# Pooling group's products: three passes over high and low parts in the place of full fp32

### What does this kernel compute?

```python
n = rmsnorm(h, ln1_g); proj = n @ w_in            # columns: pool | LRU | gate
# pooling group: 4 blocks of 128 channels, windows 2, 4, 8, 16
cs = cumsum(ug, axis=1)
d = (cs - lag) / minimum(pos, w) - ug             # window mean less the value itself
y_pool = einsum('bsgc,gcd->bsgd', d, pool_w) * pool_scale
# recurrent group
h = associative_scan(a, sqrt(1 - a*a) * (i * xc))
y_lru = h * gelu(u_gate)
h = x + concat(rmsnorm(y_pool), rmsnorm(y_lru)) @ w_out
out = rmsnorm(h + (silu(n2 @ w_gate) * (n2 @ w_up)) @ w_down)
```

### What does the change do?

The four pool products are done by `three_pass`. For this ScalarE casts the pool weights once (`pw_hi`) and each window result (`pd_hi`), and GpSimd subtracts to get `pw_lo` and `pd_lo`. `pw_lo` takes the place of the weights and `pd_lo` that of the window result; `pd_hi` lies where `t2b` of the recurrence lies (148.25 KiB), one buffer for all four blocks. The semaphores of two sets of down-projection loads are merged, and their waits count to 32.

```diff
+        pw_hi, pw_lo = at("pw_hi", 200.5, [P, GT, P], F32R), at("pw_lo", 188.25, [P, GT, P], F32R)
+        pd_hi = at("pd_hi", 148.25, [P, S], F32R)
+        pd_lo = [at(f"pd_lo{s}", 120 + 4 * s, [P, S], F32R) for s in range(2)]
...
-        dn_in = {bk: sem(f"dn_in{bk[0]}_{bk[1]}") for bk in DN_ORDER}
+        dn_in = {bk: sem(f"dn_in{bk[0]}_{bk[1]}") for bk in DN_ORDER if bk[0] != "12"}
+        for k in range(NP):
+            dn_in["12", k] = dn_in["22", k]
...
 (GpSimd, for each block c)
+                if c == 2:
+                    pool.wait_ge(pw_hi_ok, 1)
+                    pool.tensor_tensor(pw_lo[:], pool_ws[:], f32(pw_hi[:]), ALU.subtract).then_inc(pw_lo_ok, 1)
+                p = c - POOL0 - 1
+                if 0 <= p < GT:
+                    pool.wait_ge(pd_hi_ok, p + 1)
+                    pool.tensor_tensor(pd_lo[p % 2][:], xc[p % 2][:], f32(pd_hi[:]), ALU.subtract).then_inc(pd_lo_ok, 1)
...
 (ScalarE)
+            act.wait_ge(small_in, 16 * 5)
+            act.wait_ge(rb_ok, 1)
+            act.copy(pw_hi[:], pool_ws[:]).then_inc(pw_hi_ok, 1)
+
+            def pool_hi(p):
+                act.wait_ge(d_ok, p + 1)
+                if p == 0:
+                    act.wait_ge(scan_ok, GT)
+                else:
+                    act.wait_ge(poolmm_ok, 2 * p)
+                act.copy(pd_hi[:], xc[p % 2][:]).then_inc(pd_hi_ok, 1)
...
+                if 1 <= c - POOL0 - 1 < GT:
+                    pool_hi(c - POOL0 - 1)
...
                 evacuate(c, 1)
+                if c == POOL0 + 1:
+                    pool_hi(0)
                 if c + 2 < NC_IN:
                     split_w(c + 2)
...
 (TensorE)
             def pool_product(p):
-                pe.wait_ge(d_ok, p + 1)
+                pe.wait_ge(pw_lo_ok, 1)
+                pe.wait_ge(pd_lo_ok, p + 1)
...
-                    pe.matmul(pg[w % 2][:], pool_ws[:, p], xc[p % 2][:, half(i)], start=True, stop=True)\
+                    three_pass(pg[w % 2][:], [(pw_hi[:, p], pw_lo[:, p], pd_hi[:, half(i)], pd_lo[p % 2][:, half(i)])])\
                         .then_inc(poolmm_ok, 1)
```

More of the change, by code:

```diff
@@ L224, in hymba_pool_rglru_block @@
         psq_ok = sem("psq_ok")
+        pw_hi_ok, pw_lo_ok, pd_hi_ok, pd_lo_ok = (sem(n) for n in ("pw_hi_ok", "pw_lo_ok", "pd_hi_ok", "pd_lo_ok"))
         lsq_ok = sem("lsq_ok")
@@ L986, in split_dn @@
                 if pr in ("M1", "M2", "M3"):
-                    act.wait_ge(dn_in[D_BLOCK[pr], k], 16)
+                    act.wait_ge(dn_in[D_BLOCK[pr], k], 32 if pr == "M3" else 16)
                 else:
@@ L1494, in down_sum @@
                 if name == "T3":
-                    dve.wait_ge(dn_in["22", k], 16)
-                    dve.wait_ge(dn_in["12", k], 16)
+                    dve.wait_ge(dn_in["22", k], 32)
                     dve.tensor_tensor(b12, b22, b12, ALU.subtract).then_inc(dsum_ok, 1)
```

### What does the profiler show before the change?

The page is one execution under the profiler, slowest core; times in us unless marked ns, Lnnn a source line. Parts: engine busy times, 40 slices in busy tenths (PEclk is TensorE's granted clock), DMA queues, the critical chain, the costliest instruction groups (busy, mean ns, idle before and its releaser), DMA issues.

```text
span 923.8 us, 10968 instructions
## 1 busy us (share of the span) xinstructions
PE 898.2 (97%) x3955; PEld 732.8 (79%) x3955; DVE 617.0 (67%) x822; ACT 388.5 (42%) x645; POOL 317.3 (34%) x227
## 2 busy tenths in 40 slices
PE   5989999999999999999999999999999999999996
PEld 4766777888888788888888888888888888888885
DVE  5568887546478865655665656656566986687766
ACT  5657623443365533323332323332334444444455
POOL 3023424364143655546555454545551000000000
PEclk9999999999999999999999999999999999999999
DMA  9011110203202132233322323224238943333324
GB/s 319 1 46 34 34 46 23 76 17 122 61 1 70 45 126 80 92 126 92 126 79 92 130 88 126 86 85 137 81 126 295 405 154 97 97 97 98 93 89 183
DMA packets 93790, 96.43 MB, mean 104 GB/s; under 512 B 5628, under 2 KB 63528, under 8 KB 93736
## 3 DMA queue, kind: packets, MB, share of 16 engines
q1 hardware_dynamic: 83224, 76.32, 24.3%
q10 hardware_dynamic: 10512, 19.40, 6.8%
HBM read 71.33 MB, written 24.38 MB: 104 GB/s over the span
## 4 chain that ended last, share of the span: by engine, by line
PE 91%; DVE 4%; issue 2%; ACT 1%; DMA 1%; POOL 0%; DVEq 0%; ACTq 0%
PE bank L1730 23%; PE bank L1731 23%; PE bank L1732 23%; PE bank L1602 7%; PE bank L1604 6%; PE bank L1603 6%; DVE xc L1199 2%; PE bank L1619 1%; PE bank L1650 1%; PE bank L1661 1%; DVE nT_lo L1133 1%; DMA g_row<-in_ln_g 1%; DVE xc L1124 0%; PE bank L1668 0%; ACT xc L734 0%
## 5 line engine op out<-in xcount | busy, mean ns | idle before, releaser
L624 POOL TENSOR_TENSOR r_lo<-wsum_S,r_hi 128x512 fp32r<-128x512 f32 x63 | 98.8, 1568 | 125.7 <-ACT r_hi L868 125.7
L624 POOL TENSOR_TENSOR r_lo<-gu_raw,r_hi 128x512 fp32r<-128x512 f32 x84 | 116.4, 1385 | 68.0 <-ACT r_hi L868 67.9
L1730 PE MATMUL bank<-T_hi,r_lo 128*128 128x512 f32 x336 | 130.9, 390 | 0.9 <-DVE u L1457 0.9
L1732 PE MATMUL bank<-T_hi,r_hi 128*128 128x512 f32 x336 | 130.7, 389 | 0.0
L1731 PE MATMUL bank<-T_lo,r_hi 128*128 128x512 f32 x336 | 130.7, 389 | 0.0
L1730 PE MATMUL bank<-d_hi,h_lo 128*128 128x512 f32 x308 | 119.8, 389 | 0.0
L1731 PE MATMUL bank<-d_lo,h_hi 128*128 128x512 f32 x308 | 119.8, 389 | 0.0
L1732 PE MATMUL bank<-d_hi,h_hi 128*128 128x512 f32 x308 | 119.8, 389 | 0.0
L868 ACT CAST r_hi<-gu_raw 128x512 fp32r<-128x512 f32 x84 | 52.3, 622 | 131.4 <-PE bank L1732 131.4
L1730 PE MATMUL bank<-nT_hi,r_lo 128*128 128x512 f32 x252 | 98.1, 389 | 0.0
L1731 PE MATMUL bank<-nT_lo,r_hi 128*128 128x512 f32 x252 | 98.0, 389 | 0.0
(11 more groups left out here) (207 smaller groups left out, 1680.8 us busy)
## 6 DMA issues: line engine op xcount, KB each, us to landing
h_raw<-hid_ops ACTq DMA_DIRECT2D x72, 256.0 KB, 2.6
gu_raw<-in_w_ffn_gate SPq DMA_DIRECT2D x22, 512.0 KB, 3.7
gu_raw<-in_w_ffn_up SPq DMA_DIRECT2D x22, 512.0 KB, 4.8
hid_ops<-hid SPq DMA_DIRECT2D x44, 256.0 KB, 2.3
dn<-in_w_ffn_down SPq DMA_DIRECT2D x44, 256.0 KB, 10.8
hid_ops<-hsum_S SPq DMA_DIRECT2D x33, 256.0 KB, 2.6
w_raw<-in_w_in SPq DMA_DIRECT2D x12, 512.0 KB, 3.6
h<-in_x SPq DMA_DIRECT2D x8, 512.0 KB, 7.6
```

Source lines behind the costliest of these rows:

```text
L624: pool.tensor_tensor(lo_of(n)[:], a_block(f, name), f32(hi_of(n)[:]), ALU.subtract)\
L1730: pe.matmul(bank, s_lo, m_hi, start=(opens and j == 0), stop=False, skip_group_check=True)
L1732: ins = pe.matmul(bank, s_hi, m_hi, start=False, stop=(closes and j == n - 1), skip_group_check=True)
```

### How long did it take before?

| | before |
| --- | --- |
| median of 3 runs | 925.41 us (923.7 to 925.44) |
| the profiled execution's own time | 925.6 us |
| its span in the trace | 923.8 us |
| TensorE matmul busy | 898.2 us, 97% |
| VectorE busy | 617.0 us, 67% |
| ScalarE busy | 388.5 us, 42% |
| GpSimd busy | 317.3 us, 34% |
| chain that ended last, by engine | TensorE 91%, VectorE 4%, issue 2%, ScalarE 1% |

### Faster or slower?

The kernel now needs 1.3% more time.

The change makes the kernel slower: 936.7 us, the median of four runs (935.86 to 937.51), beside 924.74 us for the kernel before, a ratio of 1.0126 with a 95% interval of 1.0114 to 1.0139. The prediction was 936.0 us, 932.0 to 940.0.

What follows compares the result with a forecast made beforehand. The prediction took TensorE to bound this stretch, running input projections back to back. Its terms, +10.2 for the wait, +1.7 for the clock and -1.3 for the products, gave +10.6: 936.0 us, range 932.0 to 940.0.

Steps and rivals of the forecast that it cites:

- The wait at block 0: At block 0's pool product: the cast waits for the scan sharing its buffer, then the subtraction follows; TensorE stands about 10.2 us.
- The mis-sized term: Fourth scan of the recurrent group, ahead of block 0's cast: starts at 119.80, lasts 4.37 us, ends at 124.17.
- The clock: After TensorE's wait at block 0: a lower granted clock, as after an earlier 3.0 us wait, losing 1.7 us of work.
- The products: At the four pool products: six passes take 1.38 us instead of 1.71, saving 0.33 us a block, 1.3 us for four.
- the wait at block 3: At block 3's product: no second wait of size, up to 1 us, since VectorE catches up during the first wait.
- The step that failed: At blocks 1 to 3: the added cast and subtraction fit beside a projection of some 11 us.

### Why was the prediction right, and what it left out?

**The cause.** The kernel went from 924.7 to 936.7 us because the cast that splits a window result into its high part stands too late in ScalarE's in-order program, for block 0 also behind a scan whose buffer it takes over, and TensorE, on which most of the time hangs, stands at the product meanwhile. It stood 8.7 us at the first product (block 0) and 1.9 us at the fourth (block 3). With the same casts and subtractions, but each cast moved right behind its window result and a buffer of its own for block 0, the kernel took 927.0 us beside 925.3 before: 10 of the 12 us were gone. The three passes alone, without casts and subtractions of the window results, took 924.6 us.

**The wait at block 0** was predicted from the buffer that the high part shares with the recurrence: scan, cast, subtraction, then the product, 10.2 us. The mechanism was right and the size is 8.7 us. The mis-sized term is the scan: taken at 4.37 us from the trace before, it ran 2.29 us in the changed kernel. In the kernel before GpSimd split weights beside it (118.74 to 122.02); in the changed one that work was held back by the very cast that waited for the scan, and the scan had VectorE's full pace.

**The clock** was put at 1.7 us of lost work and measured 1.6: eight steps of TensorE after the wait took 3.41 us, where eight strides of 0.23 take 1.82, and the granted clock was 0.50 of full speed from 126 to 130 us, that is 1.2 of 2.4 GHz. The engine had stood idle for 8.7 us ahead of these steps. The Trainium skill, "TensorE: Matmul & The Clock Gate", section "What's actually happening", says that the throttled state is the default and activity releases it; by that rule, the trace agrees. That the idle time causes it is shown: with 36 matmuls of no use in the wait the clock stayed at 1.00.

**The products** were put at 1.3 us saved. Six passes took 6 x 0.23 us where the four fp32 records had taken 1.71, so the term is right at TensorE. What it is worth to the kernel is less: with the three passes alone the pool stretch (from the first projection matmul behind the last recurrent gate to the first group sum) got 0.4 us shorter, since TensorE then waited 0.4 and 0.7 us at blocks 1 and 3 for a PSUM bank that VectorE had yet to empty.

**The sum** is 8.7 + 1.9 + 1.6 - 1.3 = 10.9 us, where the spans of the two profiled executions are 10.8 us apart. Forecast was +10.6: the wait at block 0 was 1.5 us too high, and the wait at block 3, named with up to 1 us and counted as nothing, was 1.9. The two errors nearly cancel, so the closeness of the sum is in part luck.

**The step that failed** is the sentence that for blocks 1 to 3 cast and subtraction fit beside a projection of some 11 us. They have to fit between the window result and its product. The timeline of the kernel before has the ends of the window results (VectorE) and the starts of the products of blocks 1 and 3:

```profile
128.05 0.17 DVE L1238 TENSOR_TENSOR xc<-dfix,ub 128x16 f32<-128x16 f32 x1
...
130.69 1.93 PE L1661 MATMUL bank<-xc,pool_ws 128*128 128x512 f32 x4
...
138.46 0.17 DVE L1238 TENSOR_TENSOR xc<-dfix,ub 128x16 f32<-128x16 f32 x1
...
151.59 0.18 DVE L1238 TENSOR_TENSOR xc<-dfix,ub 128x16 f32<-128x16 f32 x1
...
156.04 1.88 PE L1661 MATMUL bank<-xc,pool_ws 128*128 128x512 f32 x4
```

Block 1's result was ready at 128.2 and its product started at 130.7: a lead of 2.5 us, where a cast and a subtraction take 1.05 + 2.4. Block 3's lead, from 151.8 to 156.0, was 4.3 us and would have been enough, but in the changed kernel its cast started only 3.7 us behind the result (159.8 to 163.5). TensorE's stand at block 0 hid most of this, because it gave the later blocks their lead. With block 0's wait taken away, by a buffer of its own and a cast moved up for this block alone, waits of 3.4 and 3.3 us came up at blocks 1 and 3, and the pool stretch was as long as in the changed kernel, 10.6 us over the kernel before. With only the buffer changed, block 0 still waited 4.0 us and block 3 5.5.

So the shared buffer that the prediction named was the first wait in line and not what set the time by itself: with a buffer of its own for block 0 and nothing else changed the kernel took 936.9 us. Nor was it the product's wait for the low part alone: with products that read other operands and did not wait for it, the kernel took 934.6 us, because the cast and subtraction of the next projection's weights stand behind the new ones in ScalarE's and GpSimd's programs, and TensorE stood 5.1 us for those weights, 1.8 us for later ones and 1.7 us at block 3. And what the low clock cost could not be had back by itself: with TensorE kept busy during the wait at block 0 the time was 936.5 us. It came to block 3 1.5 us sooner, waited 1.0 us longer there, and lost 1.4 us to the low clock behind that wait.

**A second way in which the late casts cost time** is in the traces, though no run tested it by itself: the window results come late as well. In the changed kernel block 3's result came at 159.8 us, 8.0 later than in the kernel before. Of this 5.0 us were there at block 2 (143.7 beside 138.6). The other 3.0 came up between blocks 2 and 3, where TensorE did not stand: 16.1 us from result to result instead of 13.1. About 16.1 us passed in every kernel with a late cast at these blocks, whatever TensorE had waited for; with every cast right behind its window result it was 14.3. What moves is GpSimd's subtraction of the next weights, behind which VectorE's additions get through: the last slowed addition ends 1.1 us after it in all three kernels. That subtraction ended 7.8 us behind block 2's result in the kernel before, 10.2 with every cast first, and 12.1 in the changed kernel, where a cast 2 us late and the new subtraction stand ahead of it.

**What stays open.** With every cast right behind its window result, 1.5 us of waits remain at block 1 (the subtraction) and at block 3 (the PSUM bank, by the releaser that the trace shows). A kernel without these was not tried. Nor were the later casts moved up with block 0's buffer left shared, so it is not known how much of the 10 us the buffer has. And of the 5.0 us by which block 2's window result came late, the share of TensorE's stand at block 0 and the share of VectorE's slower operations were not separated.

### What carries over to other kernels?

When an operand gets a new preparation chain, hold the chain's length against the lead of that operand, from its last write to its reader in the old trace, for every block and not the first alone, and count from where the chain's first operation really stands in its engine's program; a wait at the first block gives the others slack and hides their shortage. Then look at what else stands behind the new operation in each engine's in-order program: here the next weights stood behind it, so that even a product that did not wait left TensorE idle. Before taking an operation off the pacing engine, price the gain with the preparation left out: 1.3 us on TensorE were worth 0.4 in the pool stretch.

### What did the runs show of the hardware?

VectorE and GpSimd hold one another up. The timeline of the kernel before has VectorE's window operation of block 1 with GpSimd idle:

```profile
126.58 1.22 DVE L1233 SCALAR_TENSOR_TENSOR xc<-sumB,ub 128x1024 f32<-128x1024 f32 x1
```

The changed kernel's timeline has the small operation that stands behind it, beside GpSimd's weight subtraction:

```profile
127.89 2.22 DVE L1268 SCALAR_TENSOR_TENSOR dfix<-invp,sumB 128x16 f32<-128x16 f32 x1
```

In the changed kernel the 128x1024 window operation took 3.25 us from 124.61 on, where it takes 1.22 in the kernel before; GpSimd's subtraction ran from 123.41 to 126.77, and VectorE ended 1.1 us after it. The small operation of 128x16, 0.17 us in the kernel before, took 2.22 us beside GpSimd's next subtraction, and ended with it at 130.1. GpSimd loses time too: its subtraction of 3.36 us takes 2.4 at blocks 1 and 2. The scan, with two inputs from SBUF, took 2.29 us with GpSimd idle and 4.37 us in the kernel before, 2.15 us past the end of GpSimd's subtraction. The Trainium skill, "SBUF — State Buffer", section "Who interferes with whom", says that a VectorE instruction with two SBUF inputs contends with a GpSimd instruction that reads SBUF, and that whoever issues first has the port for its whole instruction; by that rule, the trace agrees: behind GpSimd's end VectorE needed 1.1 and 2.15 us, nearly the 1.22 and 2.29 us that the operations take alone.

The lower clock did not follow every wait: after waits of 1.5 us (every cast right behind its window result) and 1.9 us (the change, at block 3) the matmuls kept their 0.23 us, while the 2.8 us wait at block 3 in the kernel with TensorE kept busy at block 0 was followed by matmuls 0.43 us apart. After waits of 3.4 and 3.3 us (block 0's buffer and cast alone changed) these went on for 13 matmuls, after the change's 8.7 us for 7, so the longest wait did not cost the most.
